# Decay rows by transfers, sums of squares partly on GpSimd, and other places for convolutions, in a four-layer kernel

**Profiler page.** The page is one execution under the profiler, slowest core; times in us unless marked ns, Lnnn a source line. Parts: engine busy times, 40 slices in busy tenths (PEclk is TensorE's granted clock), DMA queues, the critical chain, the costliest instruction groups (busy, mean ns, idle before and its releaser), DMA issues.

```text
span 3537.1 us, 45070 instructions
## 1 busy us (share of the span) xinstructions
PE 3501.2 (99%) x18484; PEld 2915.6 (82%) x18484; DVE 2223.4 (63%) x2155; ACT 1601.7 (45%) x1768; POOL 599.3 (17%) x531
## 2 busy tenths in 40 slices
PE   9999999999999999999999999999999999999998
PEld 7777888888888778888888878888888888888886
DVE  5666646464656577656464658866576575875676
ACT  5555333333344565333333346543444444563554
POOL 1221000000000220000000001650000079640540
PEclk9999999999999999999999999999999999999999
DMA  6344555555555344555555545455444454445443
GB/s 221 145 163 166 189 190 186 185 189 190 187 181 188 134 171 168 185 190 190 187 185 187 202 155 188 173 189 186 148 155 149 161 185 174 147 158 183 163 159 142
DMA packets 90031, 618.45 MB, mean 175 GB/s; under 512 B 10272, under 2 KB 12576, under 8 KB 16640
## 3 DMA queue, kind: packets, MB, share of 16 engines
q1 hardware_dynamic: 84096, 601.99, 47.6%
q0 software_dynamic: 3168, 11.41, 1.0%
q10 hardware_dynamic: 2592, 2.55, 0.2%
HBM read 613.75 MB, written 2.10 MB: 174 GB/s over the span
## 4 chain that ended last, share of the span: by engine, by line
PE 96%; DVE 2%; DMA 1%; ACT 1%; issue 0%; SPq 0%; DVEq 0%; ACTq 0%
PE ps L2347 28%; PE ps L2349 14%; PE ps L2307 8%; PE ps L2306 8%; PE ps L2305 8%; PE ps L2405 3%; PE ps L2444 2%; PE ps L2766 2%; PE ps L2767 2%; PE ps L2768 2%; PE ps L2445 2%; PE ps L2446 2%; PE ps L2381 2%; PE ps L2382 2%; PE ps L2383 2%; PE ps L2407 1%
## 5 line engine op out<-in xcount | busy, mean ns | idle before, releaser
L2347 PE MATMUL ps<-act,whi 128*128 128x512 f32 x4384 | 1552.1, 396 | 2.4 <-DVE wlo L1400 2.1
L1400 DVE TENSOR_TENSOR wlo<-raw,whi 128x2048 fp32r<-128x2048 f32 x404 | 940.6, 2347 | 467.4 <-ACT whi L942 447.5
L2349 PE MATMUL ps<-act,wlo 128*128 128x256 f32 x4384 | 1234.1, 282 | 0.0
L2347 PEld LDWEIGHTS ps<-act,whi 128*128 128x128 f32 x4384 | 824.7, 188 | 203.5 <-issue 8.9
L942 ACT ACTIVATE whi<-raw 128x2048 fp32r<-128x2048 f32 x358 | 683.6, 1913 | 619.2 <-DMA raw<-in_w_down 307.5
L2349 PEld LDWEIGHTS ps<-act,wlo 128*128 128x128 f32 x4384 | 823.3, 188 | 0.5
L834 ACT ACTIVATE whi<-raw 128x2048 fp32r<-128x2048 f32 x211 | 402.8, 1913 | 300.1 <-DMA raw<-in_o_w_in 112.9
L1407 DVE TENSOR_TENSOR wlo<-raw,whi 128x2048 fp32r<-128x2048 f32 x165 | 390.1, 2368 | 158.4 <-ACT whi L834 158.4
L2305 PE MATMUL ps<-whi,act 128*128 128x512 f32 x1152 | 455.7, 396 | 0.0
L2306 PE MATMUL ps<-wlo,act 128*128 128x512 f32 x1152 | 455.2, 395 | 0.0
L2307 PE MATMUL ps<-whi,act 128*128 128x512 f32 x1152 | 455.1, 395 | 0.0
(11 more groups left out here) (415 smaller groups left out, 4516.7 us busy)
## 6 DMA issues: line engine op xcount, KB each, us to landing
raw<-in_w_up SPq DMA_DIRECT2D x128, 1024.0 KB, 4.8
raw<-in_w_down SPq DMA_DIRECT2D x128, 1024.0 KB, 4.8
raw<-in_o_w_in SPq DMA_DIRECT2D x80, 1024.0 KB, 4.8
raw<-in_e_w_in SPq DMA_DIRECT2D x64, 1024.0 KB, 4.8
raw<-in_w_in SPq DMA_DIRECT2D x60, 1024.0 KB, 4.8
raw<-in_w_o SPq DMA_DIRECT2D x32, 1024.0 KB, 4.8
raw<-in_e_w_out SPq DMA_DIRECT2D x32, 1024.0 KB, 4.8
raw<-in_o_w_out SPq DMA_DIRECT2D x32, 1024.0 KB, 4.8
```

Source lines behind the costliest of these rows:

```text
L1400: dve.tensor_tensor(wlo[:, slot, :], raw[:, slot, :], whi[:, slot, :].bitcast(F32), ALU.subtract).then_inc(sem("lo_ready"), 1)
L2347: pe.matmul(ps[:, b + f, :], whi[:, slot, w], a[:, kt, :, :].rearrange("p a t -> p (a t)"), start=(kt == 0), stop=False)
L2349: ins = pe.matmul(ps[:, b + f, S:2 * S], wlo[:, slot, w], a[:, kt, 0, :], start=False, stop=(kt == KT - 1))
```

**Old kernel.**

| | before |
|---|---|
| median of 3 runs | 3536.93 us (3535.75 to 3537.15) |
| the profiled execution's own time | 3538.89 us |
| its span in the profile | 3537.1 us |
| TensorE busy (PE) | 3501.2 us, 99% |
| its weight loads (PEld) | 2915.6 us, 82% |
| VectorE busy (DVE) | 2223.4 us, 63% |
| ScalarE busy (ACT) | 1601.7 us, 45% |
| GpSimd busy (POOL) | 599.3 us, 17% |
| moved by transfers | 618.45 MB, 175 GB/s on the mean |
| granted clock of TensorE | 0.997 of full speed |

**Reference program.**

```python
def rmsnorm_2(x, w):
    y = xf * lax.rsqrt(jnp.mean(xf * xf, axis=-1, keepdims=True) + EPS)
    ...
def lru_mlstm_layer(...):
    ...
    h = mlstm_chunkwise(q, k, v, ig, lf)                 # 4 heads of 512
    h = rmsnorm_2(jnp.transpose(h, (0, 2, 1, 3)), m_norm)
    ...
def ssd_scan(xh, dt, a, bm, cm):
    ...
    da_cs = jnp.cumsum(ch(dt * a), axis=2)
    decay = jnp.exp(jnp.where(causal, da_t[..., :, None] - da_t[..., None, :], -jnp.inf))
    cb = jnp.einsum('bclgn,bcsgn->bcgls', cm, bm)
    y_diag = jnp.einsum('bcgls,bcgels,bcsgep->bclgep', cb, decay, xdt)
    ...
def ssd_layer(x, w_in, conv_w, conv_b, dt_bias, a_log, d_skip, gnorm, w_out):
    z, xbc, dt = jnp.split(x @ w_in, [D_INNER, D_INNER + SSD_CONV_DIM], axis=-1)
    xbc = jax.nn.silu(causal_conv(xbc, conv_w, conv_b))
    ...
    y = y.reshape(bn, s, D_INNER) * jax.nn.silu(z)
    y = rmsnorm_2(y.reshape(bn, s, 8, 512), gnorm.reshape(8, 512)).reshape(bn, s, D_INNER)
    return y @ w_out
...
return rmsnorm_2(x, final_norm)
```

**Change tried.**

- The 64 rows of cumulated decay are written once to memory. For each half group two transfers on ScalarE's queue read two rows each and broadcast them over 128 partitions (256 KB) into SBUF; the minima and exponentials read them there. TensorE's broadcasting products and the wait for them are gone. The minima stand earlier in VectorE's queue, the exponentials one unit earlier in ScalarE's.
- For six of eight groups of the SSD layer, and the four heads of the mLSTM, GpSimd adds the four blocks of squares to one, and TensorE multiplies one block with ones in place of four. TensorE's sum stands behind the bases of the next group.
- Two pairs of convolutions of the SSD layer move to later groups, with their sigmoids.
- At the start the columns of the first gain are loaded first and the other vectors later, and the squares of x stand later in ScalarE's queue. At the end the order of the last eight row blocks is another.

```diff
@@ -420,7 +420,8 @@
         wif = staged[:, 1, 0, :]
         up = slice(DH, P)
         decays = cos[up, :]
-        decay_halves = [cos[0:DH, :], cos[up, :]]
+        decay_out = nc.dram_tensor("decay_rows", (N_SSD_H, S), F32, kind="Internal").ap()
+        decay_rows = [osq[:, :, :].rearrange("p a t -> p (a t)"), stdf[:, S:3 * S]]
         col_dt, col_a, col_l = sin[:, 0:P], sin[:, P:2 * P], swap[:, 0:DH]
         x_tok = squares.rearrange("p (c f) -> p c f", c=2)
         z_gate = staged[:, :, :, :].rearrange("p a b c -> p (a b c)")[:, 4 * S:6 * S]
...
@@ -530,11 +531,21 @@
             at = 2 * (n % 2) + (24 if n < 10 else 8 * (((n - 10) // 2) % 4))
             return turned[:, at:at + 2, :], turned[:, at + 4:at + 6, :]
 
+        CONV_SEQ = [0, 1, 2, 3, 4, 5, 6, 7, 10, 11, 12, 13, 8, 14, 15, 9] + list(range(16, 24))
+
+        def conv_past(n):
+
+            return CONV_SEQ.index(n) + 1 if n >= 0 else 0
+
+        def room_past(n):
+
+            return conv_past(n - 2 if n < 10 else -1 if n < 16 else n - 8)
+
         def z_tiles(m):
 
             return ssd_tiles(m // 2 + 1, True)[:, 2 * (m % 2):2 * (m % 2) + 2, :]
 
-        OUT_ORDER = [(0, 0), (0, 1), (0, 2), (1, 0), (0, 3), (1, 1), (1, 2), (1, 3)]
+        OUT_ORDER = [(0, 0), (1, 0), (0, 1), (0, 2), (0, 3), (1, 1), (1, 2), (1, 3)]
 
...
@@ -690,12 +701,19 @@
                     else:
                         ins.then_inc(done, 1)
 
+            def y_adds(g):
+
+                pool.wait_ge(sem("s_sq"), g + 1)
+                own.then(pool.tensor_tensor(squares[:, 0:2 * S], squares[:, 0:2 * S], squares[:, 2 * S:4 * S], ALU.add))
+                wait(pool, sem("s_ss"), g)
+                pool.tensor_tensor(osum[:, :], squares[:, 0:S], squares[:, S:2 * S], ALU.add).then_inc(sem("s_add"), 1)
+
             def gate_pair(n):
 
                 src, ft = conv_tiles(n)
                 room, sig = conv_room(n)
-                pool.wait_ge(sem("cv"), n + 1)
-                pool.wait_ge(sem("cv_sig"), n + 1)
+                pool.wait_ge(sem("cv"), conv_past(n))
+                pool.wait_ge(sem("cv_sig"), conv_past(n))
                 pool.tensor_tensor(src, room, sig, ALU.mult).then_inc(sem("cv_out"), 1)
...
-                    for p in range(3):
-                        pool.wait_ge(sem("x_sq1"), p + 1)
-                        cols = slice(512 * p, 512 * p + 512)
-                        pool.tensor_tensor(x[:, 1, cols], x[:, 1, cols], gain_row[:, cols], ALU.mult
-                                           ).then_inc(sem("out_gained"), 1)
                 if s.get("pre") == "xl":
                     pool.wait_ge(sem("x_turned"), T["x_turned"])
                     pool.wait_ge(sem("x_r1"), 1)
...
                             gate_pair(n - 1)
-                    gate_pair(9)
+                    gate_pair(7)
+                if s["kind"] == "ssd_out":
+                    y_adds(s["g"])
+                    pool.wait_ge(sem("gain_row"), 32)
+                    for p in range(3):
+                        pool.wait_ge(sem("x_sq1"), p + 1)
+                        cols = slice(512 * p, 512 * p + 512)
+                        pool.tensor_tensor(x[:, 1, cols], x[:, 1, cols], gain_row[:, cols], ALU.mult
+                                           ).then_inc(sem("out_gained"), 1)
+                if s["kind"] == "e_mix":
+                    for h in range(M_H):
+                        pool.wait_ge(sem("m_sq"), h + 1)
+                        own.then(pool.tensor_tensor(squares[:, 0:2 * S], squares[:, 0:2 * S], squares[:, 2 * S:4 * S],
+                                                    ALU.add))
+                        wait(pool, sem("m_ss"), h)
+                        pool.tensor_tensor(osum[:, :], squares[:, 0:S], squares[:, S:2 * S], ALU.add
+                                           ).then_inc(sem("m_add"), 1)
                 if s["kind"] == "ssd":
                     g = s["g"]
                     conv_pair(10 + 2 * g)
                     conv_pair(11 + 2 * g)
+                    if g in (1, 2):
+                        conv_pair(7 + g)
                     gate_pair(10 + 2 * g)
                     gate_pair(11 + 2 * g)
+                    if g in (1, 2):
+                        gate_pair(7 + g)
                     for m in (2 * g, 2 * g + 1):
+                        if m % 2 and g not in (3, 6):
+                            y_adds(g)
                         pool.wait_ge(sem("z_sig"), m + 1)
                         pool.tensor_tensor(z_tiles(m), z_tiles(m), z_gate.rearrange("p (a t) -> p a t", a=2), ALU.mult
...
@@ -846,6 +879,14 @@
                 wait(act, sem("z_out"), m)
                 act.activation(z_gate.rearrange("p (a t) -> p a t", a=2), z_tiles(m), ACT.Sigmoid
                                ).then_inc(sem("z_sig"), 1)
+
+            def decay_fetch(g, first):
+
+                wait(act, sem("s_w"), 4 * g + first // 2)
+                for par in range(2):
+                    h = 8 * g + first + 2 * par
+                    act.dma_start(decay_rows[par], decay_out[h:h + 2].rearrange("(a e) t -> a (e t)", a=1).broadcast_to(
+                        [P, 2 * S])).then_inc(sem(f"d_in{par}"), 16)
 
             def decay_exps(g, first):
 
...
@@ -854,7 +895,7 @@
                     act.wait_ge(sem("s_e"), 4 * g + pair + 1)
                     for e in range(2):
                         h = 8 * g + 2 * pair + e
-                        a = ps[:, 4 + pair % 2, e * S + P:e * S + 2 * P]
+                        a = decay_rows[pair % 2][:, e * S + P:e * S + 2 * P]
                         act.activation(w[:, e, P:2 * P], a, ACT.Exp, bias=col_l[:, h:h + 1])
                         act.activation(w[:, e, 0:P], w[:, e, 0:P], ACT.Exp, bias=ncol_a[:, h:h + 1])
                         ins = act.activation(w[:, e, 2 * P:3 * P], w[:, e, 2 * P:3 * P], ACT.Exp,
...
@@ -1071,10 +1112,12 @@
                         act.wait_ge(sem("row_made"), l + 1)
                         act.activation(r_row, ps[:, 6, 0:S], ACT.Copy).then_inc(sem("row_in"), 1)
                     act.wait_ge(sem("const"), 2)
-                    act.wait_ge(sem("columns_in"), 16)
+                    act.wait_ge(sem("gain_in"), 16)
                     X0 = T["x_low"] - (6 if l else 0)
                     X1 = X0 + 8
                     if l == 0:
+                        act.wait_ge(sem("x_dma1"), 32)
+                        act.dma_start(columns[:, KT:n_rows], A["vectors"][:, KT:n_rows]).then_inc(sem("columns_in"), 16)
                         turned_high(0, s["turned"], X0)
                         act.wait_ge(sem("raw0"), 16)
                         act.activation(whi[:, 0, 0:1024], raw[:, 0, 0:1024], ACT.Copy).then_inc(sem("hi_first"), 1)
@@ -1092,10 +1135,12 @@
                         if l == 0 and t in (6, 10):
                             turned_high(t - 2 if t == 6 else 6, s["turned"], X0)
                             turned_high(t - 1 if t == 6 else 7, s["turned"], X0)
-                        if l == 0 and t in (2, 7):
-                            th = t // 7
+                        if t == 14:
+                            act.wait_ge(sem("columns_in"), 16)
+                        if l == 0 and t in (9, 11):
+                            th = t // 11
                             act.activation(junk[:, th, :], x[:, th, :], ACT.Square, accum_out=ss[:, th, 0:1]).then_inc(sem("x_sq"), 1)
-                        if t == 13:
+                        if t == 14:
                             row_scale()
                         if t == 29:
                             row_in()
...
@@ -1331,21 +1373,20 @@
                     high_unit(u + 5)
                     if ended:
                         y_high(g - 1)
-                    if g == 0:
-                        conv_sigmoid(8)
                     high_unit(u + 6)
-                    high_unit(u + 7)
                     act.wait_ge(sem("d_cols"), 1)
                     decay_exps(g, 0)
-                    if g == 0:
-                        conv_sigmoid(9)
+                    high_unit(u + 7)
+                    decay_fetch(g, 4)
                     high_unit(u + 8)
                     high_unit(u + 9)
                     decay_exps(g, 4)
                     conv_sigmoid(10 + 2 * g)
-                    if g:
-                        conv_sigmoid(11 + 2 * g)
-                        z_sigmoid(2 * g)
+                    decay_fetch(g + 1, 0)
+                    conv_sigmoid(11 + 2 * g)
+                    if g in (1, 2):
+                        conv_sigmoid(7 + g)
+                    z_sigmoid(2 * g)
                 if k == "ssd_out":
                     g, u = s["g"], 2 * s["G0"]
                     z_sigmoid(2 * g - 1)
...
@@ -1420,6 +1462,7 @@
             def base_parts(g):
 
                 dve.wait_ge(sem("d_cols"), 1)
+                wait(dve, sem("s_add"), g - sum(n < g for n in (3, 6)))
                 dve.wait_ge(sem("s_cb"), g + 1)
```

(99 more changed lines are left out.)

**Estimate beforehand.** TensorE was taken as the bound, busy 3501.2 of 3537.1 us. Removing 32.9 us of products and 2 us at the start gives about 3502; 4 us given back for waits makes 3506, with 3498 to 3520 holding it 8 times in 10.

**After the run.** About level: a run takes 0.44% less time than it did.

| | before | after |
|---|---|---|
| median | 3537.15 us (3535.75 to 3538.78) | 3520.69 us (3520.32 to 3523.15) |
| ratio | | 0.9956, 95% interval 0.9943 to 0.9969 |
| span of the profiled execution | 3537.1 us | 3518.6 us |
| TensorE busy | 3501.2 us | 3471.3 us |
| TensorE idle in the span | 35.9 us | 47.3 us |

The kernel is faster by 16.5 us, where 31 were forecast, and its 3520.69 us lie just above the forecast range of 3498 to 3520. TensorE lost 29.9 us of busy time, but its idle time grew by 11.4 us.

The account below looks back on a forecast made before the run.

Parts of the forecast that it names:

- Products taken off TensorE: Three kinds of FP32 products leave TensorE: decay rows 18.1 us, group sums 9.0, mLSTM head sums 5.8; together 32.9 us.
- mLSTM sums: Four sums of the mLSTM heads go from four products to one: 5.8 us off, with enough slack for the squares.
- Decay rows from memory as a cost: VectorE, and TensorE with it, waits about 3 us longer for each of 16 broadcast pairs: 48 us; slower had chance 0.05.
- Sums of the groups: State-space layer, six of eight groups: one product for four saves 9.0 us; 4 us given back for waits, broadcasts included.
- GpSimd's two additions: Adding the blocks of squares on GpSimd costs about 1.9 and 0.8 us; for the groups, bases hide most of it.
- Start: Two squares of x, 1.90 us, move later and less data precedes TensorE's first weights: 2 us gained.
- Clock: TensorE runs at full granted clock, also in the stages that the change touches; no term for it.

**Why the prediction was right in its direction and wrong in its size.**

The forecast was 3506 us (3498 to 3520); the kernel took 3520.69 against 3537.15 before, just outside the range. The direction was right, the gain was half of what was forecast.

**The main cause.** Two convolution pairs were moved on GpSimd into groups 1 and 2 of the state-space layer. At the places they got in its queue GpSimd had no room for them: it finished its gate of z late, ScalarE stood for that gate (2.4 us in group 1, 5.3 us in group 2) with the squares next in its queue, the squares and their sum came late, and TensorE waited 12.4 us in two places and ran on at half clock. These two places cost 13.5 us more than before; with the pairs put back each was 1.3 us shorter than before. With the two pairs cut to their first tap the kernel took 3506.2 us (0.9921 of before, on a chip where before took 3535.8); the change as made has 0.9956. That the cut kernel lands near the forecast ratio of 0.9913 is in part luck, as it also has gains and losses elsewhere that the forecast did not have.

**Products taken off TensorE: right.** The decay rows were put at 18.1 us, and 16 places became 18.8 us shorter. The mLSTM sums were put at 5.8 us and gave 5.2, with no new wait: the slack there, read from the squares' and the sums' times, held.

**Decay rows from memory as a cost: none seen.** The fear that VectorE would wait for the broadcasts, with 3550 us as its price, did not come true: no wait of VectorE on a transfer stands in the state-space layer after, and the kernel with the two pairs cut kept these transfers.

**Sums of the groups: the step that failed.** The prediction took 9.0 us off for six sums and gave 4 us back for all waits, a gain of 5.0. It priced GpSimd's two additions by their length and said that the bases hide most of them. It did not price the other work that the same change put on GpSimd's queue, nor follow that queue to the squares. Over all eight groups, the wait for group 1's bases included, these places cost 7.3 us more than before. That is 12.3 us off the forecast, as much as the traces miss it by as a whole (18.6 us gained of 30.9). Group by group: groups 4, 5 and 7 gave 1.3 to 1.4 us each, near the 1.5 forecast. Group 0's place gave 6.1 us, as a wait of TensorE for GpSimd at group 1's bases (3.0 us) went with the moved pairs, which the prediction had not counted either. Groups 1 and 2 cost 13.5 us. Groups 3 and 6, whose sums stayed as they were, cost 4.0 us: TensorE came 8.5 and 15.0 us sooner than before, by the products it no longer had, and the squares only 7.3 and 13.9 us sooner. The prediction took TensorE's wait for squares before as 3.5 us in 4 cases, from a view that counts weight loads and matmuls apart; TensorE's matmuls waited 1.3 us in 2 cases before and 3.7 us after.

That the additions themselves were not to blame is shown by taking them away: with the sums of groups 1 and 2 back on TensorE the kernel took 3524.8 us (0.9969), and TensorE waited 5.1 and 5.5 us for the squares at these two sums. The additions took 1.3 to 1.5 and 0.7 us there, under the forecast 1.9 and 0.8. That neither of the two places tried is free is shown by putting the pairs back: then groups 1 and 2 were 7.8 and 8.3 us cheaper, but the sum of group 0 and the bases of group 1 together 14.1 us dearer, and the kernel took 3519.5 us (0.9954). So moving the pairs neither made nor lost time that the medians show; it moved the wait, and the forecast had counted on there being none at either place. Whether a third place is free stays open: GpSimd stood idle for 5.9 us in each of groups 1 and 2, ahead of the group's own second pair, with the moved pair queued behind it.

**Start: wrong, by 0.4 to 1.9 us.** The gain was put at 2 us. Squares of x moved off the path and did their part: a wait of 2.4 us before a product is gone. (The row that the prediction read as two squares of 1.90 us together is one square; the other took 1.9 us more.) But ScalarE now waited for x before it issued the later vectors, ahead of its first high parts. The first product came 2.8 us later, at half clock. The net was 0.1 us in this trace and 0.8 to 1.6 us in the three others with the same start. With the transfer behind the first high parts, it was 3.0 us; the medians (3521.05 against 3520.69, where the kernel before took 3535.8 and 3537.15) don't tell the two apart.

**End: put at nothing.** The other order of the last eight row blocks was left out of the sum. It gave 1.1 us in every trace: a wait of 0.9 us there is gone.

**Clock: not in the sum.** The prediction had TensorE at full clock in the stages that the change touches, though in the trace before it ran at half clock for 3.4 us at the start and for 3.4 us after the wait for group 1's bases. Up to the last 20 us, stretches at half clock sum to 17.1 us in the trace before and 37.5 us after. The waits at the two late sums were paid for twice, first as idle time (5.9 and 6.5 us), then at half rate: against the kernel with the pairs put back, the places were 7.8 and 8.3 us longer. Not every such stretch hangs on the change. One of 3.4 us ahead of the mLSTM's projections stands in the trace of the change alone, with a wait of 1.8 us in front of it where five other traces have 1.5 to 1.7. After a wait of 1.9 us at group 3's sum the clock fell in the trace of the change and stayed at 1.00 in that with the transfer moved. So a short wait may or may not cost half rate as well, and traces with the same code there differ by 1 to 2 us in such a place. The Trainium skill, in TensorE: Matmul & The Clock Gate, section What's actually happening, says that the clock gate lets only part of the pulses through unless TensorE has lately been busy. The trace agrees: the granted clock is 0.50 from 3064.8 to 3071.6 us, during and after a wait, and 1.00 from there to the next wait.

**What to carry to other kernels.**

When a change hands work to a little-used engine, add up everything it hands over in the same stretch, and follow that engine's queue through the buffers it frees to what the busiest engine needs next; a low average (GpSimd 17%) says nothing of a stretch in which it is the path. Work moved from one full place to another moves the wait with it, so test a move by cutting the moved work as well as by putting it back. A wait put in a queue for a harmless transfer delays everything behind it. And before 1 or 2 us at one place are given a cause, look at the same place in other traces with the same code there.

**What the runs showed of the hardware.**

GpSimd's multiplication of 128x256 took about half a microsecond alone, and 3.1 to 3.2 on the mean of two when VectorE subtracted low parts at the same time. The timeline after, of both engines:

```profile
3097.08 0.93 POOL L695 TENSOR_SCALAR wide<-wide_b,columns 128x256 f32<-128x256 f32 x2
...
3102.65 6.46 POOL L695 TENSOR_SCALAR wide<-wide_a,columns 128x256 f32<-128x256 f32 x2
3103.29 0.95 DVE L1500 TENSOR_TENSOR sq<-sq,rstd 128x768 f32<-128x768 f32 x1
3104.16 4.68 DVE L1442 TENSOR_TENSOR wlo<-raw,whi 128x2048 fp32r<-128x2048 f32 x2
```

Two of them took 0.93 us at 3097 and 6.46 us across two low parts of together 4.68 us. So a convolution pair that needs 8 multiplications and 3 additions took 13.3 us at 3099, of which 5.5 were this. The Trainium skill, in SBUF — State Buffer, section SBUF: two separate sides, says that VectorE and GpSimd share one pair of ports, which one instruction holds to its end while the other engine blocks; for VectorE this holds, among others, of instructions with two inputs in SBUF, beside a GpSimd instruction that reads SBUF, as here. These times agree with it: the two multiplications took 1.85 and 4.62 us, and each ended 0.3 us after an instruction of VectorE's (3104.24 and 3108.84). The trace of before has the same lengthening (6.46 us for two such instructions), so it is no part of what the change altered; it makes a pair dearer than its instructions by themselves.
